# Second layer of a two-layer transformer: keys and values of two branches as seven block products each

## The diff under test

The selected and the window keys become one unit `keys`, the two sets of values one unit `values`: the two blocks of columns of a unit are the two branches, taken from the two slots 5 and 6. Each has seven products, four weight sums and seven additions. The products p1, p2, p6, p7, p4 of both units (all that the selected branch needs) stand ahead of the softmax steps, p5 and p3 of the keys in step 0 and those of the values in step 3. The key blocks for the other half of the partitions are spread by copies on ScalarE in SBUF instead of copies out of PSUM.

```diff
+            "keys": {"p1": (0, ("qb", "p3")), "p2": (0, None), "p6": (1, ("qb", "p5")), "p7": (1, None),
+                     "p4": (0, ("keys", "p2")), "p5": (1, ("values", "p2")), "p3": (1, None)},
+            "values": {"p1": (1, ("keys", "p7")), "p2": (1, None), "p6": (0, ("keys", "p4")), "p7": (0, None),
+                       "p4": (0, ("values", "p7")), "p5": (1, ("keys", "p3")), "p3": (1, None)}})
...
-        for n, g in ((5, 3), (6, 5)):
-            fixed_freed[1][n] = (proj_ready[1], g)
+        fixed_freed[1][5] = (product_done, products_through("values", "p2"))
+        fixed_freed[1][6] = (product_done, products_through("values", "p3"))
...
-                  {0: [("proj", 9)], 1: [("cmp", 0), ("half", 10)], 3: [("proj", 10)], 7: [("out", 0)], 8: [("out", 1)], 10: [("out", 2)], 12: [("out", 3)],
+                  {0: [("proj", ("keys", REST))], 1: [("cmp", 0)], 3: [("proj", ("values", REST))], 7: [("out", 0)], 8: [("out", 1)], 10: [("out", 2)], 12: [("out", 3)],
...
+                    if u == "values":
+                        for t in range(HALF_K):
+                            last = mm(bank[b][:, at:at + 2 * P], x[:, t, :], w[:, t, :], start=(t == 0), stop=(t == HALF_K - 1))
+                        last.then_inc(product_done, 1)
+                        continue
...
             unit_products("qb", "p7", "p5", "p3", "p4")
+            for n in (5, 6):
+                arrived(1, n)
+            unit_products("keys", "p1", "p2")
             pe.wait_ge(chidT_ready, 1)
...
-            nsa_group(7)
+            unit_products("keys", "p6", "p7", "p4")
...
-            nsa_group(8)
+            unit_products("values", "p1", "p2")
...
             last.then_inc(cs_ready, 1)
+            unit_products("values", "p6", "p7", "p4")
...
-                    if s == 0:
+                    if s == 0 and l == 0:
                         scale_job(0)
                     if 2 <= s <= n_steps:
                         scale_job(s - 1)
                     beside_step(l, s)
+                    if s == 0 and l == 1:
+                        scale_job(0)
...
+            def add_joint_products(u, *names):
+
+                c11, c12, c21, c22 = [unit_c(u, tt, n) for tt in range(NT) for n in range(2)]
+
+                def add(to, p, c):
+                    v.scalar_tensor_tensor(to, unit_result(u, p), unit_scale[u], c, ALU.mult, ALU.add).then_inc(product_added, 1)
...
-            add_products("qb", "c11", "u2", "u3", "c22", "u4", "c12", "c21")
+            add_products("qb", "c11", "u2", "u3")
+            weights_here(5)
+            weights_here(6)
+            dve.wait_ge(chid_psum, 1)
+            sum_w_blocks("values", "t3", "t1", "t2")
+            add_products("qb", "c22", "u4")
+            sum_w_blocks("values", "t4")
+            sum_w_blocks("keys", "t3")
+            sum_w_blocks("keys", "t1")
+            add_products("qb", "c12", "c21")
+            sum_w_blocks("keys", "t2")
+            add_joint_products("keys", "c11")
+            dve.wait_ge(product_done, products_through("qb", "p4"))
+            sum_w_blocks("keys", "t4")
             dve.wait_ge(ckv_psum, 1)
...
+            add_joint_products("keys", "u2", "u3")
             v.memset(cmp_p, 0.0).then_inc(cs_centred, 1)
+            add_joint_products("keys", "c21")
             dve.wait_ge(csT_psum, 1)
             v.tensor_copy(cmp_sT[:, 0, :], bank[2][:, :]).then_inc(csT_dve, 1)
-            nsa_copy(8)
+            add_joint_products("values", "c11")
...
+            add_joint_products("values", "u2", "u3")
             dve.wait_ge(cs_exp, 1)
...
+            add_joint_products("values", "c21")
             dve.wait_ge(bias_reloaded, 16)
...
+            def spread_keys(b):
+
+                act.wait_ge(product_added, adds_through("keys", ("c21", "c12")[b]))
+                for half in (slice(DH, P), slice(0, DH)):
+                    s_.copy(nsa_kT[half, b, 2:4, :], nsa_kT[DH:P, b, 0:2, :]).then_inc(keys_spread, 1)
+                act.wait_ge(keys_spread, 2 * b + 2)
+                s_.copy(nsa_kT[DH:P, b, 0:2, :], nsa_kT[0:DH, b, 0:2, :]).then_inc(proj_act[1], 1)
```

More of the change, by code:

```diff
@@ L200, in unit_operands @@
         def unit_operands(w, w_sums, x_sums):
-            (b11, b12), (b21, b22) = w_blocks(w)
+            (b11, b12), (b21, b22) = w
             t2, t3, t4 = w_sums
@@ L208, in build @@
         unit_w, unit_of, unit_w_sums, unit_scale, unit_layer, unit_banks = {}, {}, {}, {}, {}, {}
-        SHARED_BANKS = {u: {"p1": "p2", "p6": "p7", "p5": "p3"} for u in ("q1", "k1")}
+        SHARED_BANKS = {u: {"p1": "p2", "p6": "p7", "p5": "p3"} for u in ("q1", "k1", "keys", "values")}
         X_SUMS_BEFORE = (0, 4)
@@ L225, in build @@
         cmp_p = work[:, 5120:6144].rearrange("p (t h n) -> p t h n", t=NT, n=32)
-        cmp_sT = work[:, 6144:7168].rearrange("p (b n) -> p b n", b=2)
+        cmp_sT = softmax_area[:, 1024:2048].rearrange("p (b n) -> p b n", b=2)
         blank = work[:, 7168:7680]
@@ L229, in build @@
         kv_rows = work[:, 5120:6144].rearrange("p (b n q) -> p b n q", b=2, n=2)
-        NSA_UNITS = {"kv": 1.0, "qa": DH ** -0.5, "qb": DH ** -0.5}
+        NSA_UNITS = {"kv": 1.0, "qa": DH ** -0.5, "qb": DH ** -0.5, "keys": 1.0, "values": 1.0}
         unit_scale.update(NSA_UNITS)
@@ L238, in build @@
             "qb": {"p1": (5, ("kv", "p3")), "p2": (1, ("qa", "p5")), "p6": (0, ("qa", "p3")), "p7": (5, ("qb", "p1")),
[1 row of a table removed]
[5 rows of a table added]
         unit_w_sums.update({"kv": [w_rows(softmax_area[:, 1024 * n:1024 * (n + 1)]) for n in (1, 2, 3)],
                             "qa": [w_rows(work[:, 1024 * n:1024 * (n + 1)]) for n in (2, 3, 4)],
-                            "qb": [w_rows(softmax_area[:, 1024 * n:1024 * (n + 1)]) for n in (1, 2, 3)]})
+                            "qb": [w_rows(softmax_area[:, 1024 * n:1024 * (n + 1)]) for n in (1, 2, 3)],
+                            "keys": [w_rows(softmax_area[:, 1024 * n:1024 * (n + 1)]) for n in (1, 2, 3)],
+                            "values": [w_rows(part) for part in (softmax_area[:, 0:1024], acc[:, 0, :], acc[:, 1, :])]})
         MOBA_UNITS = {"k0": 1, "q1": 4, "k1": 5}
@@ L259, in unit_c @@
                 return (qT if u == "q1" else kT)[:, first:first + 2, at]
+            if u == "keys":
+                return nsa_kT[:, n, 0:2, at]
+            if u == "values":
+                return nsa_v[:, n, tt, :].rearrange("p (n q) -> p n q", q=P)
             if u == "kv":
@@ L420, in build @@
         loaded = [sem(f"loaded{s}") for s in range(NSLOT + 5)]
+        keys_spread = sem("keys_spread")
         def count_of(*order):
@@ L440, in build @@
             ("qa", ("p1",)),
-            ("qb", ("p1",)))
+            ("qb", ("p1",)),
+            ("keys", ("p1",)),
+            ("values", ("p1",)))
         adds_through = count_of(
@@ L456, in build @@
             ("qa", ("t3", "t1", "t2", "t4")),
-            ("qb", ("t3", "t1", "t2", "t4")))
+            ("qb", ("t3", "t1", "t2", "t4")),
+            ("values", ("t3", "t1", "t2", "t4")),
+            ("keys", ("t3", "t1", "t2", "t4")))
         product_done, product_copied, product_added = sem("product_done"), sem("product_copied"), sem("product_added")
@@ L460, in build @@
         for u, n in (("kv", 0), ("qa", 1), ("qb", 2)):
-            unit_w[u] = slot8(ring_use["fixed", 1, n, 0])
-        unit_of.update({u: unit_operands(unit_w[u], unit_w_sums[u], nsa_x_sums) for u in ("kv", "qa", "qb")})
+            unit_w[u] = w_blocks(slot8(ring_use["fixed", 1, n, 0]))
+        both = [slot8(ring_use["fixed", 1, n, 0]) for n in (5, 6)]
+        for u, at in (("keys", 0), ("values", 2 * P)):
+            unit_w[u] = [[w[:, HALF_K * k:HALF_K * (k + 1), at:at + 2 * P] for w in both] for k in range(2)]
+        unit_of.update({u: unit_operands(unit_w[u], unit_w_sums[u], nsa_x_sums) for u in NSA_UNITS})
         for u, n in MOBA_UNITS.items():
-            unit_w[u] = slot8(ring_use["fixed", 0, n, 0])
+            unit_w[u] = w_blocks(slot8(ring_use["fixed", 0, n, 0]))
             unit_of[u] = unit_operands(unit_w[u], unit_w_sums[u], x_sums)
@@ L627, in build @@
         ADDS_BEHIND = {FOUR: ("c11", "u2", "u3"), THREE: ("c22", "u4", "c12", "c21")}
+        REST = ("p5", "p3")
         beside = [{0: [("proj", ("q1", FOUR))], 1: [("proj", ("q1", THREE))], 2: [("proj", ("k1", FOUR))], 3: [("proj", ("k1", THREE))],
                    5: [("out", 0)], 6: [("out", 1)], 7: [("out", 2)], 8: [("out", 3)], 9: [("out", 4)], 10: [("out", 5)]},
-                  {0: [("proj", 9)], 1: [("cmp", 0), ("half", 10)], 3: [("proj", 10)], 7: [("out", 0)], 8: [("out", 1)], 10: [("out", 2)], 12: [("out", 3)],
+                  {0: [("proj", ("keys", REST))], 1: [("cmp", 0)], 3: [("proj", ("values", REST))], 7: [("out", 0)], 8: [("out", 1)], 10: [("out", 2)], 12: [("out", 3)],
                    14: [("out", 4)], 16: [("out", 5)], 18: [("out", 6)]}]
@@ L991, in attention @@
                             project(k)
```

(69 more changed lines are left out.)

## What the kernel has to compute

```python
proj = x @ w_in
sizes = [H * d] + [Hkv * d] * 6 + [3 * H]
q, kc, vc, ks, vs, kw, vw, g = jnp.split(proj, np.cumsum(sizes)[:-1].tolist(), axis=-1)
...
o_c = jnp.einsum('hgqn,hnd->hgqd', p_c.astype(vcm.dtype), vcm)
...
s_s = jnp.einsum('hgqd,hqnkd->hgqnk', qc, kg).astype(jnp.float32) * scale
...
o_s = jnp.einsum('hgqnk,hqnkd->hgqd', p_s.astype(vg.dtype), vg)
...
s_w = jnp.einsum('hgqd,hkd->hgqk', qc, kwin).astype(jnp.float32) * scale
...
o_w = jnp.einsum('hgqk,hkd->hgqd', p_w.astype(vwin.dtype), vwin)
...
return gc[..., 0:1] * o_c + gc[..., 1:2] * o_s + gc[..., 2:3] * o_w
```

## Where the time went without the edit

| what | before |
|---|---|
| median of 3 runs | 1195.28 us (1195.17 to 1195.92) |
| the profiled execution's own time | 1194.18 us |
| its span | 1192.4 us |
| TensorE busy (PE) | 1010.8 us, 85% |
| VectorE busy (DVE) | 342.9 us, 29% |
| ScalarE busy (ACT) | 184.7 us, 15% |
| chain that ended last | PE 55%, DMA 41%, DVE 2% |
| 633 to 651 us (compressed branch, groups 7 and 8) | PE busy 18.00 of 18.00 us, DVE 4.21 us, DMA share 0.33 |
| 651 to 671 us (first softmax steps, groups 9 and 10) | PE busy 19.50 of 20.00 us, DVE 12.85 us, DMA share 0.55 |
| 671 to 723 us (rest of the softmax steps) | PE busy 50.23 of 52.00 us, DVE 36.52 us, DMA share 0.37 |

### Profiler output for the unedited kernel

One profiled execution on the slowest core, in us unless ns is written; L12 is line 12 of the kernel. 1 busy time (PEld: TensorE's weight loads), 2 busy tenths in 40 slices (PEclk: granted clock), 3 DMA queues, 4 the chain that ended last, 5 costly groups with the idle time before them and its releaser, 6 DMA issues.

```text
span 1192.4 us, 18810 instructions
## 1 busy us (share of the span) xinstructions
PE 1010.8 (85%) x7832; PEld 565.2 (47%) x7832; DVE 342.9 (29%) x868; ACT 184.7 (15%) x474; POOL 55.7 (5%) x133
## 2 busy tenths in 40 slices
PE   9999999976698966678899999999966888865766
PEld 7595544543343533343698655444533433433432
DVE  4745612221111111111563675313211111111112
ACT  1023211100010100000321662110100010100002
POOL 1012010000000000000100220100000000000000
PEclk9999999997799988789999999999988899978889
DMA  9937999999999999999993609999999999999995
GB/s 355 370 142 291 344 393 419 425 427 427 427 427 429 427 427 428 426 426 422 375 363 135 234 10 371 374 421 426 425 429 428 426 427 428 427 427 429 427 426 225
DMA packets 59350, 449.08 MB, mean 377 GB/s; under 512 B 4580, under 2 KB 10981, under 8 KB 32637
## 3 DMA queue, kind: packets, MB, share of 16 engines
q1 hardware_dynamic: 57248, 442.52, 90.3%
q0 software_dynamic: 1680, 4.88, 1.1%
q10 hardware_dynamic: 332, 0.42, 0.1%
HBM read 446.72 MB, written 1.07 MB: 376 GB/s over the span
## 4 chain that ended last, share of the span: by engine, by line
PE 55%; DMA 41%; DVE 2%; issue 1%; SPq 1%; ACT 1%; DVEq 0%
PE bank L1187 15%; DMA ring<-in_moe_w_down 14%; DMA ring<-in_moe_w_up 11%; DMA ring<-in_moe_w_gate 10%; PE bank L967 6%; PE bank L1151 5%; PE bank L1038 5%; DMA bias<-in_moe_w_up 5%; PE bank L1272 3%; PE bank L1248 2%; PE bank L1436 2%; PE bank L1287 2%; PE bank L1009 1%; PE bank L1533 1%; PE bank L937 1%; PE bank L1259 1%
## 5 line engine op out<-in xcount | busy, mean ns | idle before, releaser
L1187 PE MATMUL bank<-ring,work 128*32 128x256 f32 (+1 forms) x2656 | 331.0, 483 | 108.9 <-DMA ring<-in_moe_w_up 36.2
L1187 PEld LDWEIGHTS bank<-ring,work 128*32 128x32 f32 (+1 forms) x2656 | 152.4, 133 | 242.2 <-issue 211.8
L1899 DVE TENSOR_TENSOR work<-work,bank 128x256 f32<-128x256 f32 (+1 forms) x32 | 15.6, 488 | 520.0 <-PE bank L1187 520.0
L1272 PE MATMUL bank<-ring,work 128*32 128x512 f32 x576 | 91.0, 613 | 11.3 <-DMA ring<-in_moe_w_down 6.9
L1187 PE MATMUL bank<-softmax_area,work 128*32 128x256 f32 (+1 forms) x352 | 66.2, 506 | 34.4 <-DMA ring<-in_moe_w_gate 25.6
L1912 DVE TENSOR_TENSOR xs<-xs,bank 128x512 f32<-128x512 f32 x112 | 71.0, 682 | 41.4 <-PE bank L1290 23.2
L1187 PE MATMUL bank<-bias,work 128*32 128x256 f32 (+1 forms) x384 | 77.9, 492 | 0.0
L1151 PE MATMUL bank<-work,acc 128*128 128x128 f32 (+1 forms) x448 | 75.5, 323 | 0.0
L1151 PEld LDWEIGHTS bank<-work,acc 128*128 128x128 f32 x448 | 66.0, 191 | 16.6 <-issue 11.5
L1187 PEld LDWEIGHTS bank<-softmax_area,work 128*32 128x32 f32 (+1 forms) x352 | 32.2, 141 | 67.0 <-issue 61.2
L2317 ACT COPY work<-bank 128x256 f32<-128x256 f32 (+1 forms) x32 | 13.6, 426 | 321.5 <-PE bank L1224 252.3
(11 more groups left out here) (322 smaller groups left out, 1264.7 us busy)
## 6 DMA issues: line engine op xcount, KB each, us to landing
ring<-in_moe_w_gate SPq DMA_DIRECT2D x44, 2048.0 KB, 29.8
ring<-in_moe_w_up SPq DMA_DIRECT2D x40, 2048.0 KB, 28.9
ring<-in_moe_w_down SPq DMA_DIRECT2D x36, 2048.0 KB, 29.1
softmax_area<-in_moe_w_down SPq DMA_DIRECT2D x8, 2048.0 KB, 25.8
ring<-in_moe_w_down SPq DMA_DIRECT2D x12, 1024.0 KB, 8.1
ring<-in_moe_w_gate SPq DMA_DIRECT2D x12, 1024.0 KB, 8.8
bias<-in_moe_w_gate SPq DMA_DIRECT2D x6, 2048.0 KB, 34.3
softmax_area<-in_moe_w_up SPq DMA_DIRECT2D x6, 2048.0 KB, 28.1
```

Of the source, the lines that this page charges most:

```text
L1187: last = mm(bank[2 + k][row:row + cap, 0:width], xgT_of(group_of[i])[:, t, at + e * cap:at + (e + 1) * cap], w[e](t)[:, part * width:(part ...
L1272: last = mm(bank[5][row:row + CAP_NARROW, :], hidT_narrow[:, m, CAP_NARROW * e:CAP_NARROW * (e + 1)], w[e](m)[:, n * 512:(n + 1) * 512], s ...
```

## Forecast, written ahead of the run

TensorE was taken to set the pace where the change acts, the full DMA behind the last scores. Waits of 3.7 + 0.9 + 1.3 less 3.4 us saved gave 2.5 us late, so 1197.8 us, range 1194.8 to 1200.4.

## On the chip

Run time went up by 0.51%.

The changed kernel takes 1201.15 us (median of 5 runs, 1199.51 to 1204.95) against 1195.28 us before: a ratio of 1.0051, with a 95% interval of 1.0040 to 1.0062, slower by about 5.9 us. The profiled execution took 1204.95 us, with a span of 1203.2 us; it is the longest of the five.

What follows compares the result with a forecast made beforehand.

Steps and rivals of the forecast that it cites:

- the last scores 2.5 us late: Second layer, up to the last scores: three waits less the saved products, 3.7 + 0.9 + 1.3 - 3.4 = 2.5 us.
- Direction: Whole kernel: slower with chance 0.46, within 0.2% with 0.38, faster with 0.16.
- the main wait: First key product of the second layer: its bank waits for addition c12, TensorE idle 3.7 us.
- The step that failed: Chain at the first key product: 3.7 us of idle TensorE, block products at 1.79 us each.
- The saving: Second layer's chain: four groups, 28.4 us, become fourteen products, 25.0 us, so 3.4 us leave it.
- The value product p4 waits for its bank: Value unit: p4 reuses the bank that two additions read, about 0.9 us of waiting.
- The first softmax step: There three VectorE additions stand ahead of the scaling and the next scores, 1.3 us.
- a delay of the last scores passes to the end: Large expert loads wait for the last scores, then the DMA is full at 426 GB/s: later scores, later end.
- The case for an end that is not slower: Softmax steps: VectorE work overlaps existing waits, leaving 3.7 us against 3.4 us, which gives 1195.6 us.

Runs made afterwards that it cites:

- The third execution of the changed kernel: The changed kernel with no edit, executed once more with a trace: 1205.21 us.

## Looking back

### Why the prediction was wrong in its size

The main cause of the loss is the order of work on VectorE: the addition c12 stands behind eight other operations, six of them weight sums of 1.2 us, and the first key product needs the bank that c12 reads. TensorE stands idle for 3.4 us, and the products behind run in part at half clock, 1.6 to 2.7 us more. That is shown: with c12 and c21 moved ahead of three of the sums, and nothing else, the kernel took 1195.72 us instead of 1201.15 us, a ratio of 1.0006 (0.9996 to 1.0015) to the kernel before; and six idle sums put into the kernel before at that place, without any block product of the change, cost it 4.9 us (1200.36 us against 1195.47 us in the same session).

The forecast put the last scores 2.5 us late; the traces show 5.0 to 6.1 us. The 2.5 to 3.6 us between them are the lower clock behind the wait (1.6 to 2.7 us), which the forecast left out, and a saving that came out 0.9 us smaller; the other terms differ by 0.3 us or less.

Point by point, for the 1197.8 us that were forecast (range to 1200.4), with 1201.15 us measured:

- Direction and the main wait. Forecast: the first key product waits for c12, 3.7 us. Measured 3.43 us, from the end of the last query product at 635.61 us to 639.04 us. This step held.
- The step that failed: the wait was priced by its idle time alone, 3.7 us, with the products behind it at 1.79 us each, as at full speed. In three of three traced executions TensorE's clock fell to 0.50 there, and the two key products took 6.49, 5.44 and 5.44 us; with the wait taken away or filled with dummy products they took 3.81 and 3.84 us at clock 1.00. So in the traces the term was 3.4 plus 1.6 to 2.7, 5.0 to 6.1 us.
- The saving, forecast as 3.4 us, was sized too large. The four old groups stand in the chain of the kernel before with 7.10 + 7.10 + 7.10 + 3.46 + 3.65 = 28.4 us. In the kernel with the additions moved ahead, the pieces of the chain that hold the fourteen products add up to 3.81 + 5.56 + 3.65 + 3.47 + 1.99 + 3.78 + 3.65 = 25.9 us, so 2.5 us are saved. Two products that stand alone took 3.81 us, where the 1.79 us each of the forecast would give 3.58; that was not counted.
- The value product p4 waits for its bank, which two additions read: forecast 0.9 us, measured 1.0 us. This step held.
- The first softmax step: forecast 1.3 us through three additions on VectorE. Measured 1.5 us, but what ended the wait was ScalarE: three copies that spread the window keys, 0.62 us each, behind the last of the additions. The size came out by luck: the engine was another one.
- The sum up to the last scores, with what was measured: 3.4 + 1.6 + 1.0 + 1.5 - 2.5 = 5.0 us. From the layer's first block product to the load that waits for the last scores, two traced executions of the changed kernel took 135.10 us against 130.10 us before, plus 5.0, and the one with the longer time at half clock shows plus 6.1.
- That a delay of the last scores passes to the end: held. From the load that they release to the end it took 479.0 us before and 480.2 to 480.6 us in the changed kernel, with the DMA full at 425 to 426 GB/s in between. For 147 us behind that load, the DMA queue's loads were issued within 0.05 us of their places in the kernel before, in every traced execution; the rest of 1.2 to 1.6 us comes later, among the experts' loads, where the times of issue scatter by some us both ways, and its cause was not shown.
- The case for an end that is not slower had the additions of the softmax steps overlap with waits that were there already. They did not: the 0.5 and 1.2 us that TensorE waited there before are still there, beside the new 1.5 us.

The saving itself was real, but of 2.5 us, and the two smaller waits (1.0 and 1.5 us) take it up. So even without the main wait the kernel ends level with the one before.

The Trainium skill's page "TensorE: Matmul & The Clock Gate", in "Part 1: The HAM clock gate", says that the array has two clock rates, that an idle array falls to the lower one and that work brings it back, and that the same kernel can meet it differently from run to run. The traces agree on the levels, 0.50 and 1.00 in these rows, on the return, with the clock back at 1.00 from 645.5 us on in the execution profiled first, and on the variation: the two products took 6.49 us in one execution and 5.44 us in two. On the fall they agree in part: it came behind the idle stretch in three executions of the changed kernel, and not in the kernel before with six idle sums, where the stretch was as long.

What stays open is how much of the 5.9 us the clock accounts for. Its fall costs 1.6 to 2.7 us in the traces. But the changed kernel with four dummy products of TensorE put into the wait, which held the clock at 1.00, took 1201.02 us, a ratio of 1.0045 (1.0032 to 1.0059), which these runs cannot tell from the 1201.15 us of the changed kernel. Part of every time is the end of the first layer, which moved the second layer's first product by up to 4.4 us between executions. Counted from that product to the end, the traced execution with the dummy products took 613.7 us, against 615.3 to 616.6 us in three of the changed kernel and 609.1 us before: 1.6 to 2.9 us less, which is about what the clock's fall costs, but it is one execution. In the same way the 4.9 us that the six idle sums cost in the median are 3.1 us in the trace (612.2 against 609.1 us), and where the difference lies was not shown.

### What to carry to other kernels

When products are replaced by fewer products and more vector work, read off which addition frees which bank, and put that addition ahead of every sum that nobody waits for yet: here the order alone was worth 5.4 us, more than the scheme saves. Price an idle stretch of TensorE with the products behind it at either clock, and read from the trace which it was. And count for a saving in products only what is left of it after the new waits: 2.5 us were saved, and 2.5 us of small waits came with them.

### What had not been expected of the hardware

The clock's fall does not simply follow from the length of an idle stretch. Behind 3.4 us without work it fell to 0.50 in three executions of the changed kernel, in one of them already during the wait (0.83 on average over it), in the others only when the products ran again; behind 3.4 us of idle time in the kernel before with six dummy sums put among VectorE's additions it stayed at 1.00.

The end of the first layer, where these kernels do the same work, adds to this, as the clock fell there behind shorter stretches. In the execution of the kernel before with the dummy sums and in the first profiled one of the changed kernel, TensorE waited 2.08 and 2.18 us for a load of expert weights; the clock then fell to 0.50, and the eight products behind the next wait took 3.79 and 3.78 us. The third execution of the changed kernel shows the same, with 2.31 and 3.79 us. In the execution of the kernel with dummy products in its later wait, the same wait was 0.79 us long, and the eight products took 1.99 us at clock 1.00. The two stretches, of the kernel with the dummy sums and of the one with dummy products:

```profile
578.00:582.00 4.00, 4.00 (x9) 1.47 (x10) 1.94 (x5) 1.64 (x3) 2.80 (x5) 0.50 1.06 389
```
```profile
577.90:579.80 1.90, 1.90 (x9) 0.67 (x9) 0.78 (x2) 1.41 (x2) 1.90 (x4) 1.00 1.05 386
```

So the second layer's first product began at 586.4 to 587.7 us in the three executions with this fall and at 583.3 to 584.8 us in the four without it, and two traces have to be lined up there before their stretches are compared.
